# Filler products and later transposes at the start of a one-core transformer kernel

## The chip, the cores and the metric

One core of a Trainium2 chip runs the whole program. The metric is the device time of one execution in microseconds. Its five engines are TensorE (PE; PEld is its load of the stationary operand), VectorE (DVE), ScalarE (ACT), GpSimd (POOL) and SyncE (SP), which here only issues DMAs. Each engine takes its own instructions in the order in which the program lists them, and engines wait for each other at semaphores.

## What is computed

Two layers of one kind and one layer of another, on 256 rows of width 2048. The part that runs first, and the only one in which the change lies, is the product of the memory with its key and value weights:

```
kv = jnp.einsum('bmd,dn->bmn', mem, w_mem_kv)      # mem 256 x 2048, w_mem_kv 2048 x 1024 per layer
k_mem, v_mem = jnp.split(kv, 2, axis=-1)
```

Everything behind it is alike in kind: projections of x, attention of three sorts, an output projection, layer norm; then a second block with a convolution and a wide feed-forward part.

## The kernel before

All weights pass once through TensorE, in numbered blocks of 512 KB (g = 0, 1, ...; a ring of four buffers each for `raw`, `high`, `low`). A block is loaded into `raw` by SP (line 1854), rounded to `high` in the type fp32r (ACT, line 920; for block 0 alone DVE, line 1401), and the remainder `low = raw - high` is formed (DVE, line 492; later partly POOL). SP loads block g + 4 when `low` of block g is there. `weight_block` (line 640) then makes two passes: the high pass multiplies `high` with the high and low part of the activations, the low pass multiplies `low` with the high part. Even blocks of a chunk take the high pass first, odd ones the low pass first. For the first chunk ("mk", 0, 0), blocks 0 to 3, the high pass is 8 products of 512 columns (line 675) and the low pass 8 of 256 columns (line 690).

The activations of the memory must be transposed first. Four DMAs of 512 KB bring `mem` into `x_nat` (line 1860; SP issues them alternately with raw blocks 0 to 3). Eight units u = 0 to 7 ("memT", u) are transposed, each by four transposes of 128x128 into one of two banks `tb` (line 608); `mem_unit(u)` waits for its DMA (two units to each), and for its bank, which is free when unit u - 2 has left it. ACT then writes the unit's high part (line 925, `unit_high`), and DVE its low part (line 1296, `unit_low`, which counts up `xt_ready`). Block b reads units 2b and 2b + 1.

The order of the three engines at the start is written out by hand. TensorE: units 0 and 1; then for b = 0, 1, 2, ...: units 2b + 2 and 2b + 3 (up to 7), then block b (lines 819 to 827). ACT: units 0 to 3, rounding of block 1, units 4 and 5, rounding of block 2, units 6 and 7, rounding of block 3, then blocks 4 and on. DVE: rounding of block 0, units 0 and 1, `low` of block 0, units 2 and 3, `low` of block 1, units 4 and 5, `low` of block 2, units 6 and 7, `low` of block 3. POOL loads `x` over the memory in `x_nat` once unit 7 is transposed and block 1 is done (line 1883). TensorE transposes `x` (units "xT") behind blocks 9, 11, ..., 23, and goes on to layer 0 at block 30.

Of the kernel before, what the change touches and what calls it, by code (L numbers as in the profile page):

```python
# [39 lines left out]
P = 128  # L40
# [189 lines left out]
def build(nc, a, out):  # L230
    by, chunk_at, acc_users = plan(a)
    with ExitStack() as ctx:
# [3 lines left out]
        def sem(name):  # L236
            return ctx.enter_context(nc.semaphore(name))
# [17 lines left out]
        sc = sb("sc", [P, 2, ST, S])  # L255
# [89 lines left out]
        def vec(name, n):  # L345
# [20 lines left out]
            cum_ready decay_ready rel_ready rel_used hi_ready xt_ready var_ready std_ready nmr_ready  # L366
            norm_ready aff_ready sum_ready sq_ready xres_ready rs_ready rt_ready vg2_ready qk2_ready
            sig_ready vraw_ready hT_ready conv_step low_pool yc_ready csq_ready cn_ready silu_ready ch_ready ct_ready
            relu_ready fsq_ready fin_ready out_done dve_done norm_dve rows_half mw_landed mw_high mw_low mw_ready csum_ready""".split()
        (ident_landed, tables_landed, rows_landed, rowp_landed, rowf_landed, high_ready,  # L370
         low_ready, block_used, s_full, o_full, m_ready, e_ready, r_ready, p_ready, pt_ready, y_ready,
         yhi_ready, yt_ready, kq_ready, v_ready, g_ready, rot_ready, nar_ready, flog_in, flog_e, flog_ln,
# [1 line left out]
         hi_ready, xt_ready, var_ready, std_ready, nmr_ready, norm_ready, aff_ready, sum_ready, sq_ready,  # L374
         xres_ready, rs_ready, rt_ready, vg2_ready, qk2_ready, sig_ready, vraw_ready, hT_ready,
         conv_step, low_pool, yc_ready, csq_ready, cn_ready, silu_ready, ch_ready, ct_ready, relu_ready,
         fsq_ready, fin_ready, out_done, dve_done, norm_dve, rows_half, mw_landed, mw_high, mw_low, mw_ready, csum_ready) = (sem(n) for n in names)
        mem_landed, x_landed = ([sem(f"{n}_landed{i}") for i in range(4)] for n in ("mem", "x"))
        raw_landed = [sem(f"raw_landed{i}") for i in range(RING)]
        t_full = [sem(f"t_full{i}") for i in range(2)]  # L380
# [117 lines left out]
        def _(pe):  # L498
# [113 lines left out]
            def operands_ready(c, i):  # L612

                k, first = c.name, c.nk * i // 2 + c.nk // 2
                if k[0] in ("mk", "mv"):
                    pe.wait_ge(xt_ready, first)
                elif k[0] == "mw":
                    pe.wait_ge(mw_low, i + 1)
                elif k[0] == "fv" and k[2] == 0:
                    pe.wait_ge(hi_ready, 8 + 8 * k[1] + first)  # L620
                elif k == ("v2", 0):
                    pe.wait_ge(hi_ready, 24 + first)
                elif k in (("f1", 0, 0), ("f1", 0, 1)):
                    pe.wait_ge(xt_ready, 32 + first - (0 if i % 2 else 1))
                elif k[0] in ("o", "oa", "ob", "f2") and k[-1]:

                    pass
                elif k[0] == "o":

                    pe.wait_ge(yt_ready, 16 * k[1] + HF + HM + (2 * i - 4 if 3 <= i < 6 else 0))  # L630
                elif k[0] == "oa":
                    pe.wait_ge(yt_ready, 32 + 2 * i + 2)
                elif k[0] == "ob" and i == 0:
                    pe.wait_ge(yt_ready, 32 + H2)
                elif k[0] == "ob":
                    pe.wait_ge(ct_ready, i)
                elif k[0] == "f2":
                    pe.wait_ge(yt_ready, 40 + 8 * k[1] + i + 1)

            def weight_block(g, rows=(0, 1), between=None):  # L640

                c, i = chunk_at[g]
                k = c.name
                outs = [accs(c)[:, s, :] for s in range(2)]
                if i == 0 and c.acc >= 2:
                    acc_released(acc_users[c.acc - 2])
                vhs, vls, both = (yh, yl, yhl) if k[0] in ("mk", "mv", "o", "oa", "ob", "f2") else (xh, xl, None)
                if k[0] == "mw":
                    vhs, vls = mwh, mwl
                operands_ready(c, i)  # L650

                wh, wl = part(high, g), part(low, g)
                tiles = [(t, c.kt0 + c.nk * i + t, s) for t in range(c.nk) for s in rows[:len(outs)]]

                xl_last = k[0] == "fv" and k[2] == 0 or k == ("v2", 0)

                def low_rows(stop):

                    pe.wait_ge(xt_ready, (24 if k[0] == "v2" else 8 + 8 * k[1]) + c.nk * i // 2 + c.nk // 2)
                    for t, kt, s in tiles:  # L660
                        ins = pe.matmul(outs[s], vls[:, kt, s * P:s * P + P], wh[:, t, :], start=False,
                                        stop=stop and t == c.nk - 1)
                    return ins

                def with_high(start, stop):
                    pe.wait_ge(high_ready, g + 1)
                    for t, kt, s in tiles:
                        if k in (("f1", 0, 0), ("f1", 0, 1)) and (t, s) == (2, rows[0]):
                            pe.wait_ge(xt_ready, 32 + c.nk * i // 2 + c.nk // 2)
                        first, last = start and t == 0, stop and t == c.nk - 1  # L670
                        at = slice(s * P, min(s * P + P, c.width if c.flipped else S))
                        vh, vl = vhs[:, kt, :], vls[:, kt, :]
                        if c.flipped:
                            vhl = both[:, :, kt, :] if both is not None else flat(xhl[:, kt])
                            ins = pe.matmul(acc[:, 2 * (c.acc % 2) + s, :], wh[:, t, at], vhl, start=first, stop=last)  # L675
                        elif xl_last:
                            pe.matmul(outs[s], vh[:, at], wh[:, t, :], start=first, stop=False)
                        else:
                            pe.matmul(outs[s], vh[:, at], wh[:, t, :], start=first, stop=False)  # L679
                            ins = pe.matmul(outs[s], vl[:, at], wh[:, t, :], start=False, stop=last)  # L680
                    return None if xl_last else ins

                def with_low(stop):
                    low_taken(pe, g)
                    for t, kt, s in tiles:
                        last = stop and t == c.nk - 1
                        at = slice(s * P, min(s * P + P, c.width if c.flipped else S))
                        vh = vhs[:, kt, :]
                        if c.flipped:
                            ins = pe.matmul(acc[:, 2 * (c.acc % 2) + s, S:2 * S], wl[:, t, at], vh, start=False, stop=last)  # L690
                        else:
                            ins = pe.matmul(outs[s], vh[:, at], wl[:, t, :], start=False, stop=last)  # L692
                    return ins

                if xl_last:
                    if i % 2:
                        with_low(False)
                        with_high(False, False)
                    else:
                        with_high(i == 0, False)  # L700
                        with_low(False)
                    ins = low_rows(i == c.n - 1)
                elif c.blocks.index(g) % 2:
                    with_low(False)
                    if between:
                        prob_transposes(*between)
                    ins = with_high(False, g == c.blocks[-1])
                else:
                    with_high(g == c.blocks[0], False)
                    if between:  # L710
                        prob_transposes(*between)
                    ins = with_low(g == c.blocks[-1])
                if 1 in rows:
                    ins.then_inc(block_used, 1)
                elif g == c.blocks[-1]:
                    ins.then_inc(rows_half, 1)
# [30 lines left out]
            def prob_transposes(l, kind, h):  # L747

                j = job_no(l, kind, h)
                pe.wait_ge(p_ready, j + 1)  # L750
                t = t_begin(("P", j))
                blocks = [(0, 0), (1, 0), (0, 1), (1, 1)] if kind == "mem" else [(0, 0), (1, 0), (1, 1)]
                for n, (s, kk) in enumerate(blocks):
                    ins = pe.transpose(t[:, n * P:n * P + P], sc[:, j % 2, s, kk * P:kk * P + P], ident)
                t_end(ins, ("P", j))
# [60 lines left out]
                transpose_unit(("memT", u), x, 256 * u)  # L816


            pe.wait_ge(ident_landed, 16)
            mem_unit(0)  # L820
            mem_unit(1)
            for b in range(MEM_SLOTS):

                for u in (2 * b + 2, 2 * b + 3):
                    if u < 8:
                        mem_unit(u)
                weight_block(b)
                if 8 <= b < 24 and b % 2 == 1:
                    u = (b - 8) // 2
                    pe.wait_ge(x_landed[u // 2], 16)  # L830
                    transpose_unit(("xT", u), x, 256 * u)
# [433 lines left out]
        def _(dve):  # L1265
# [123 lines left out]
            def attention(l, b, table):  # L1389
# [7 lines left out]
                if b in table:  # L1397
                    max_of_scores(l, *table[b])

            dve.wait_ge(raw_landed[0], landed[0])  # L1400
            dve.tensor_copy(part(high, 0), part(raw, 0)).then_inc(high_ready, 1)
            for u in range(8):
# [560 lines left out]
```

## Time and profile before

| | us |
|---|---|
| median of three runs | 2153.55 (2152.66 to 2155.40) |
| the profiled execution, device time | 2152.28 |
| its span, first to last instruction | 2150.3 |
| TensorE busy | 2126.1, 99% of the span |
| VectorE, ScalarE, GpSimd busy | 1299.4, 1104.6, 400.0 |
| granted TensorE clock, mean | 0.999 |

The device time exceeds the span by 2 us. The table says that TensorE has work nearly all the time; what it does not say is where the some 24 us without work lie, and at which speed the products of the first microseconds ran. The granted clock is a column of the profile: 1.00 is 2.4 GHz, 0.50 is 1.2 GHz.

### The profile page before, as it was taken

What the parts mean: (1) busy time and instruction counts of PE and PEld (TensorE: products, weight loads), DVE (VectorE), ACT (ScalarE), POOL (GpSimd) and SP (SyncE); (2) the same over time, 40 slices, a digit from 0 to 9 for tenths busy, and PEclk for the clock granted to TensorE, in tenths of its full rate; (3) what the DMA queues carried; (4) which work ended last, traced back from release to release, by engine and by line L of the source; (5) the groups of instructions that cost most, each with busy time, mean ns of one, the idle gap of its engine ahead of it and who ended that gap; (6) DMA issues with size and microseconds to landing.
All of it is one profiled execution on the core that took longest, in us unless ns stands there. A gap on an engine that the chain in (4) does not pass through costs nothing. (4 is left out here: it accounts for less than half of the span.)

```text
span 2150.3 us, 29235 instructions
## 1 busy us (share of the span) xinstructions
PE 2126.1 (99%) x11604; PEld 1842.0 (86%) x11604; DVE 1299.4 (60%) x1884; ACT 1104.6 (51%) x1541; POOL 400.0 (19%) x173
## 2 busy tenths in 40 slices
PE   8999999999999999999999999999999999999998
PEld 7888888888988888888888888888888888888886
DVE  5554448765577447856578678766555555555555
ACT  4444554454465565555455455656435534544543
POOL 0000333441000233442006876000000000000000
PEclk9999999999999999999999999999999999999999
DMA  8676545656676654665656655646666666666654
GB/s 278 195 189 187 165 139 168 185 165 190 184 214 186 172 155 149 181 171 174 189 177 204 187 178 159 213 137 206 193 192 190 190 192 193 189 195 189 192 190 146
DMA packets 325031, 395.17 MB, mean 184 GB/s; under 512 B 20848, under 2 KB 252912, under 8 KB 324128
## 3 DMA queue, kind: packets, MB, share of 16 engines
q1 hardware_dynamic: 323104, 383.21, 59.4%
q0 software_dynamic: 1792, 10.10, 1.3%
q8 instruction: 92, 1.51, 0.3%
q14 instruction: 43, 0.35, 0.1%
HBM read 391.16 MB, written 2.10 MB: 183 GB/s over the span
## 5 line engine op out<-in xcount | busy, mean ns | idle before, releaser
L920 ACT ACTIVATE high<-raw 128x1024 fp32r<-128x1024 f32 (+2 forms) x732 | 762.8, 1046 | 771.2 <-PE acc L675 198.3
L492 DVE TENSOR_TENSOR low<-raw,high 128x1024 fp32r<-128x1024 f32 (+2 forms) x577 | 708.1, 1229 | 612.3 <-ACT high L920 609.5
L675 PE MATMUL acc<-xhl,high 128*128 128x512 f32 x3200 | 767.0, 391 | 1.2 <-issue 1.2
L675 PEld LDWEIGHTS acc<-xhl,high 128*128 128x128 f32 x3200 | 587.4, 188 | 115.3 <-issue 2.0
L492 POOL TENSOR_TENSOR low<-raw,high 128x1024 fp32r<-128x1024 f32 x156 | 391.7, 2516 | 715.3 <-ACT high L920 715.1
L690 PE MATMUL acc<-xhl,low 128*128 128x256 f32 x3200 | 436.5, 286 | 1.0 <-DVE xhl L1778 0.7
L690 PEld LDWEIGHTS acc<-xhl,low 128*128 128x128 f32 x3200 | 414.4, 191 | 16.9 <-DVE xhl L1778 1.1
L679 PE MATMUL acc<-high,yhl 128*128 128x512 f32 (+1 forms) x1036 | 380.1, 373 | 1.2 <-DVE work L1704 0.6
L680 PE MATMUL acc<-high,yhl 128*128 128x512 f32 (+1 forms) x1036 | 378.8, 372 | 0.0
L692 PE MATMUL acc<-low,yhl 128*128 128x512 f32 (+1 forms) x1036 | 242.0, 374 | 0.2
L679 PEld LDWEIGHTS acc<-high,yhl 128*128 128x128 f32 x1036 | 195.2, 188 | 35.8 <-DVE work L1704 1.0
L680 PEld LDWEIGHTS acc<-high,yhl 128*128 128x128 f32 x1036 | 195.2, 188 | 33.8
L692 PEld LDWEIGHTS acc<-low,yhl 128*128 128x128 f32 x1036 | 182.9, 189 | 33.7 <-DVE yhl L1387 1.0
L1286 DVE TENSOR_TENSOR acc<-acc,cross 128x512 f32<-128x512 f32 x103 | 71.5, 694 | 57.9 <-ACT cross L940 57.7
L1668 DVE SCALAR_TENSOR_TENSOR tb<-work,params,tb 128x256 f32<-128x256 f32 x232 | 93.5, 480 | 0.0
L952 ACT ACTIVATE sc<-sc,small 128x128 f32<-128x128 f32 x64 | 28.6, 448 | 94.3 <-DVE small L1362 94.2
L679 PE MATMUL acc<-high,xhl 128*128 128x512 f32 (+2 forms) x224 | 73.7, 341 | 0.1
L680 PE MATMUL acc<-high,xhl 128*128 128x512 f32 (+2 forms) x224 | 73.1, 339 | 0.0
L692 PE MATMUL acc<-low,xhl 128*128 128x512 f32 (+2 forms) x320 | 72.7, 360 | 0.0
L940 ACT ACTIVATE cross<-acc 128x512 f32<-128x512 f32 x104 | 60.4, 581 | 1.9 <-PE acc L675 1.9
L692 PEld LDWEIGHTS acc<-low,xhl 128*128 128x128 f32 x320 | 53.7, 188 | 8.5 <-issue 1.3
L679 PEld LDWEIGHTS acc<-high,xhl 128*128 128x128 f32 x224 | 42.3, 189 | 5.2 <-issue 0.7
(224 smaller groups left out, 1321.4 us busy)
## 6 DMA issues: line engine op xcount, KB each, us to landing
raw<-in_w_in SPq DMA_DIRECT2D x328, 512.0 KB, 3.8
raw<-in_w_ff SPq DMA_DIRECT2D x256, 512.0 KB, 4.2
raw<-in_w_out SPq DMA_DIRECT2D x91, 512.0 KB, 4.4
raw<-in_w_mem_kv SPq DMA_DIRECT2D x32, 512.0 KB, 4.9
raw<-in_w_in SPq DMA_DIRECT2D x16, 256.0 KB, 2.7
raw<-in_w_out SPq DMA_DIRECT2D x10, 256.0 KB, 2.8
x_nat<-in_mem SPq DMA_DIRECT2D x4, 512.0 KB, 7.7
x_nat<-in_x POOLq DMA_DIRECT2D x4, 512.0 KB, 6.5
```

The source lines that it names most:

```text
L492: eng.tensor_tensor(part(low, g), part(raw, g), part(high, g).bitcast(F32), ALU.subtract).then_inc(ready, 1)
L675: ins = pe.matmul(acc[:, 2 * (c.acc % 2) + s, :], wh[:, t, at], vhl, start=first, stop=last)
L679: pe.matmul(outs[s], vh[:, at], wh[:, t, :], start=first, stop=False)
L680: ins = pe.matmul(outs[s], vl[:, at], wh[:, t, :], start=False, stop=last)
L690: ins = pe.matmul(acc[:, 2 * (c.acc % 2) + s, S:2 * S], wl[:, t, at], vh, start=False, stop=last)
L692: ins = pe.matmul(outs[s], vh[:, at], wl[:, t, :], start=False, stop=last)
L920: act.activation(part(high, g), part(raw, g), ACT.Copy).then_inc(high_ready, 1)
L940: act.activation(cross, crosses(c), ACT.Copy).then_inc(cross_ready, 1)
L952: ins = act.activation(sc[:, j % 2, s, 0:n], src, ACT.Exp, bias=nmx[:, r:r + 1], accum_out=rs[:, r:r + 1])
L1286: dve.tensor_tensor(out, accs(c), cross, ALU.add).then_inc(folded, 1)
L1668: ins = dve.scalar_tensor_tensor(out=cv[:, ct, :] if tap == TAPS - 1 else sums_at, in0=src, scalar=w, in1=sums_at, op0=ALU.mult, op1=ALU.add)
```

## The change

Four edits, all in the order of TensorE's first instructions, and one instruction on DVE.

1. DVE's first instruction is now a memset of a corner of `sc` (128x128, f32) to 1.0, which counts up a new semaphore `spin_ready`. TensorE waits for it and makes 12 products of that corner with itself into `sbank`, whose contents nobody reads, before it waits for the identity and the memory.
2. Eight more such products stand between unit 1 and block 0.
3. The units 2b + 2 and 2b + 3 are no longer ahead of block b but between its two passes, for b = 0, 1, 2.
4. In chunk ("mk", 0, 0) the odd blocks, which take the low pass first, wait at their beginning only for the high parts of their units (`hi_ready`), and for the low parts (`xt_ready`) ahead of the high pass.

The order on ACT, POOL and SP is unchanged, and so is that on DVE behind the memset.

```diff
...
@@ -612,7 +612,9 @@
             def operands_ready(c, i):
 
                 k, first = c.name, c.nk * i // 2 + c.nk // 2
-                if k[0] in ("mk", "mv"):
+                if k == ("mk", 0, 0) and i % 2:
+                    pe.wait_ge(hi_ready, first)
+                elif k[0] in ("mk", "mv"):
                     pe.wait_ge(xt_ready, first)
                 elif k[0] == "mw":
                     pe.wait_ge(mw_low, i + 1)
@@ -637,7 +639,7 @@
                 elif k[0] == "f2":
                     pe.wait_ge(yt_ready, 40 + 8 * k[1] + i + 1)
 
-            def weight_block(g, rows=(0, 1), between=None):
+            def weight_block(g, rows=(0, 1), between=None, units=()):
 
                 c, i = chunk_at[g]
                 k = c.name
@@ -704,11 +706,17 @@
                     with_low(False)
                     if between:
                         prob_transposes(*between)
+                    for u in units:
+                        mem_unit(u)
+                    if k == ("mk", 0, 0):
+                        pe.wait_ge(xt_ready, c.nk * i // 2 + c.nk // 2)
                     ins = with_high(False, g == c.blocks[-1])
                 else:
                     with_high(g == c.blocks[0], False)
                     if between:
                         prob_transposes(*between)
+                    for u in units:
+                        mem_unit(u)
                     ins = with_low(g == c.blocks[-1])
                 if 1 in rows:
                     ins.then_inc(block_used, 1)
@@ -816,15 +824,20 @@
                 transpose_unit(("memT", u), x, 256 * u)
 
 
+            def warm_up(count):
+
+                for _ in range(count):
+                    pe.matmul(sbank[:, 0:P], sc[:, 0, 0, 0:P], sc[:, 0, 0, 0:P], start=True, stop=True)
+
+            pe.wait_ge(spin_ready, 1)
+            warm_up(12)
             pe.wait_ge(ident_landed, 16)
             mem_unit(0)
             mem_unit(1)
+            warm_up(8)
             for b in range(MEM_SLOTS):
 
-                for u in (2 * b + 2, 2 * b + 3):
-                    if u < 8:
-                        mem_unit(u)
-                weight_block(b)
+                weight_block(b, units=(2 * b + 2, 2 * b + 3) if b < 3 else ())
                 if 8 <= b < 24 and b % 2 == 1:
                     u = (b - 8) // 2
                     pe.wait_ge(x_landed[u // 2], 16)
@@ -1397,6 +1410,7 @@
                 if b in table:
                     max_of_scores(l, *table[b])
 
+            dve.memset(sc[:, 0, 0, 0:P], 1.0).then_inc(spin_ready, 1)
             dve.wait_ge(raw_landed[0], landed[0])
             dve.tensor_copy(part(high, 0), part(raw, 0)).then_inc(high_ready, 1)
             for u in range(8):
```

## Rows read from the trace of the kernel before

**Rows 1.** Page of the whole run: span, and busy time of TensorE.
```profile
span 2150.3 us, 29235 instructions
...
PE 2126.1 (99%) x11604; PEld 1842.0 (86%) x11604; DVE 1299.4 (60%) x1884; ACT 1104.6 (51%) x1541; POOL 400.0 (19%) x173
```
**Rows 2.** Timeline of the start: start, length, engine, operation [idle before it <- releaser].
```profile
0.74 1.28 ACT L925 ACT_TABLE_LOAD   x1 [0.74 <-PEq L1957]
...
5.98 1.94 PE L608 MATMUL tb<-consts,x_nat 128*128 128x128 f32 x8 [5.98 <-DMA x_nat<-in_mem]
...
7.66 0.70 DVE L1401 CAST high<-raw 128x1024 fp32r<-128x1024 f32 x1 [7.66 <-DMA raw<-in_w_mem_kv]
...
8.27 1.28 DVE L1296 TENSOR_TENSOR yhl<-tb,yhl 128x512 fp32r<-128x512 f32 x2
...
9.10 1.94 PE L608 MATMUL tb<-consts,x_nat 128*128 128x128 f32 x8 [1.19 <-DVE yhl L1296]
...
10.69 3.62 PE L675 MATMUL acc<-yhl,high 128*128 128x512 f32 x8
...
14.16 1.11 PE L690 MATMUL acc<-yhl,low 128*128 128x256 f32 x8
...
15.11 1.04 PE L608 MATMUL tb<-consts,x_nat 128*128 128x128 f32 x8
...
15.90 1.20 PE L690 MATMUL acc<-yhl,low 128*128 128x256 f32 x8
...
16.44 1.29 DVE L1296 TENSOR_TENSOR yhl<-tb,yhl 128x512 fp32r<-128x512 f32 x2 [2.56 <-ACT yhl L925]
...
16.71 1.06 ACT L920 ACTIVATE high<-raw 128x1024 fp32r<-128x1024 f32 x1
...
16.94 2.01 PE L675 MATMUL acc<-yhl,high 128*128 128x512 f32 x8
...
17.81 1.22 DVE L492 TENSOR_TENSOR low<-raw,high 128x1024 fp32r<-128x1024 f32 x1
...
18.78 1.03 PE L608 MATMUL tb<-consts,x_nat 128*128 128x128 f32 x8
...
20.46 0.84 POOL L1883 DMA_DIRECT2D x_nat<-in_x  x1 [20.01 <-PE tb L608]
...
22.86 1.19 PE L690 MATMUL acc<-yhl,low 128*128 128x256 f32 x8 [0.27 <-DVE low L492]
```
**Rows 3.** The same timeline cut at 20.3 us, VectorE alone.
```profile
21.49 1.23 DVE L492 TENSOR_TENSOR low<-raw,high 128x1024 fp32r<-128x1024 f32 x1
```
**Rows 4.** DMA issues of the start; issue to landing up to 45 us, x_nat, then raw.
```profile
2.71 0.47 SPq L1854 DMA_DIRECT2D raw<-in_w_mem_kv  x1
...
4.76 1.55 SPq L1860 DMA_DIRECT2D x_nat<-in_mem  x1
...
DMA to landing us min/median/max: 4.4/6.8/9.9
...
DMA to landing us min/median/max: 3.4/6.0/9.8
```
**Rows 5.** Two plain f32 products at full speed, timeline of TensorE at 225 us.
```profile
225.23 0.39 PE L743 MATMUL sbank<-work 128*128 128x128 f32 x2
225.46 0.60 PE L744 MATMUL sbank<-work 128*128 128x256 f32 x2
```
**Rows 6.** VectorE's memset of a like size, from the groups by line.
```profile
L1681 DVE MEMSET work<- 128x240 f32 x1 | 0.3, 258 | 0.0
```
**Rows 7.** TensorE's waits from 25 us on, the first of eleven groups: total, times, longest.
```profile
PE acc L677 <- issue: 1.4, 2, 0.7
```
**Rows 8.** Last products (timeline), then stretches at the end: busy times, granted clock.
```profile
2141.11 0.39 PE L680 MATMUL acc<-high,yhl 128*128 128x512 f32 x1
...
2143.00:2144.00 1.00, 0.00 (x0) 0.00 (x0) 0.63 (x4) 0.40 (x3) 0.00 (x0) 0.97 0.59 199
2144.00:2145.00 1.00, 0.00 (x0) 0.00 (x0) 0.86 (x5) 0.00 (x0) 0.00 (x0) 0.50 0.00 0
```

## Prediction: what the change does to the time

> **What bounds the kernel now.** I read the page first: TensorE is busy for 2126.1 of 2150.3 us [rows 1], so only some 24 us can come from filling its gaps, and anything that makes it later by one microsecond makes the end later by one. I then read TensorE's waits: from 25 us on the largest group is 1.4 us, two waits of 0.7 [rows 7], released by work on the chip that shifts along with TensorE. No later wait on a fixed time is there to swallow a gain or a loss, so the question is at what time TensorE gets through blocks 0 to 3. For that I read the timeline of the first 24 us [rows 2].
>
> There the reader sees three things. TensorE does nothing until the memory lands at 5.98. Its products are slow at first: eight transposes take 1.94 us, with one alone 0.45, so they start 0.21 apart; at 18.78 eight take 1.03, or 0.11 apart. The first eight products of 512 columns need 3.62 us, the same eight at 16.94 need 2.01. From 14.16 on all is fast. So TensorE runs at its lower level (1.2 GHz) up to about 14.0 and at 2.4 GHz behind it, though it had begun at 5.98 and only paused for 1.19 us; the column of the granted clock shows 1.00 here all the same. And third: what feeds a block is a chain over three engines. The units' transposes at 15.11 are followed by their high parts and the rounding of block 2 on ACT (to 16.71 + 1.06 = 17.77), low parts on DVE (to 16.44 + 1.29 = 17.73), and `low` of block 2 (17.81 + 1.22 = 19.03), 3.9 us behind the transposes' start. The next chain runs from 18.78 to `low` of block 3 at 21.49 + 1.23 = 22.72 [rows 2, 3], and TensorE's low pass of block 3 starts at 22.86, 4.08 us behind the transposes' start, after a wait of 0.27. In the kernel before a whole pass or two lie between the transposes and the need for them, which covers the chain; that cover is what edit 3 changes.
>
> **Part by part.** *Memset and twelve fillers.* The engines begin at 0.74 [rows 2]. A memset of 128x240 took 0.26 us [rows 6]; one of 128x128 is taken at 0.1 to 0.26, so the fillers begin near 1.0. A plain f32 product of 128 columns is two records and 0.23 us at full speed (225.46 - 225.23, [rows 5]); at the lower level I estimate 0.43 (two records 0.21 apart) to 0.46. Twelve take 2.8 us at full speed and 5.1 to 5.5 at the lower: they end between 3.8 and 6.5, against the memory's landing at 5.98. At worst units 0 and 1 are 0.5 us late. That costs nothing: DVE cannot start on them before it has rounded block 0, whose data land at 7.66, and begins them at 8.27 and ends at 9.55 [rows 2]. So block 0 may start at about 9.6 (it waits for both low parts), against 10.69 before. DVE's memset lies in its idle 7.66 us.
>
> *Eight more fillers.* From units 0 and 1 (end 6.9 at full speed, 8.1 at the lower) they last 8 x 0.23 = 1.8 or 8 x 0.43 to 0.46 = 3.4 to 3.7: to 8.7 or to 11.8. In the first case they hide under DVE's work up to 9.55; in the second they hold block 0 back by 2.2. When does the clock rise? Before, it rose 3.3 us after the first product of block 0 and 8.0 us after the first transpose [rows 2]. Fillers from 1.0 on without a pause put that at 4.3 by the one distance and 9.0 by the other; at 9.0 the fillers would end at about 10.4. I take the first, since the fillers are products without a break; block 0 then starts at 9.6, with 0.8 as the upper end of the cost.
>
> *The moved transposes.* Durations at full speed, start to start: a high pass 18.78 - 16.94 = 1.84, eight transposes 15.90 - 15.11 = 0.79, a low pass 0.95 to 1.04 (14.16 to 15.11, 15.90 to 16.94) [rows 2]. Then: high pass of block 0 from 9.6 to 11.45; units 2 and 3 to 12.24 (both banks are free, and their memory landed by 9.1 [rows 2]); low pass of block 0 to 13.2. Block 1 begins with its low pass, which needs `low` of block 1; ACT rounds block 1 only behind units 2 and 3, so this is the chain of 4.08 us from 11.45: 15.53. TensorE stands still for 2.3 us. The raw blocks are there: block 1 was issued at 2.71, memory part 3 at 4.76, and the longest landings are 9.8 and 9.9 [rows 4], hence at most 12.5 and 14.7.
> Edit 4 takes away the wait for the low parts at the start of block 1 and 3. It is worth nothing, since `low` of the block follows the low parts on DVE and comes later anyway.
> Block 1: low pass to 16.57, units 4 and 5 to 17.36, high pass to 19.2. Block 2 starts with the high pass, which needs the rounding of block 2 and the low parts of unit 5: 2.66 and 2.62 us behind the transposes' start (17.77 and 17.73 less 15.11), so 19.23. TensorE goes on with no more than 0.15 of a wait: 19.35 to 21.2, units 6 and 7 to 22.0, low pass to 23.0. Block 3 wants `low` of block 3, again 4.08 behind the transposes: 21.2 + 4.08 = 25.28. A second stall of 2.3 us.
> Before, the same point, the start of the low pass of block 3, was at 22.86, with all units transposed in both kernels. **The sum is 25.28 - 22.86 = +2.4 us.** The early start (1.1) and the high pass at full speed (3.62 against 2.01 in length) are spent on two stalls of 2.3.
>
> *What moves with it.* ACT and DVE keep their order. SP loads block 5 when `low` of block 1 is there, at about 15.4, and block 7 when that of block 3 is there, at 25.1 instead of 22.72 [rows 3]; TensorE's use of either is as much later. POOL's load of `x` waits for unit 7 and block 1, so it goes from 20.46 [rows 2] to some 22.5; its first use is behind block 9. Both are hidden; if not, they cost a part of the same 2.4 us again.
>
> **Rivals.** *A, the clock falls in the stalls.* At the end of the trace the last product starts at 2141.11 and lasts 0.39; the granted clock is 0.97 of full over the microsecond from 2143.0 and 0.50 in the next [rows 8], so it fell some 2.4 us behind the last product. The stalls here are 2.3. For it: that nearness, and that before them stand eight transposes and a short pass. Against it: the engine comes back before the 2.4 us are over. Its price: if the level stays low for as long as the rise took behind block 0's first product, 3.3 us, the work in them is half, so 1.65 us per stall. One fall gives +4.1, both +5.7 (2159.3), which is slower than before by over 0.2%; only both together pass that bound.
> The Trainium skill ("TensorE: Matmul & The Clock Gate", Part 4) says that transposes do not count as work for the clock as other products do. By that rule the transposes ahead of each stall would not help to hold the clock, which speaks for this rival; the trace agrees in so far as the transposes from 5.98 on brought no rise, and products did.
>
> *B, the fillers do not raise the clock.* It stays low to 14.0 as before. Block 0 begins at 11.8 at the lower level, its high pass ends near 14.7, and all behind it is 3.2 later: +5.6, or 2159.1. Against it: twenty products without data waits are more than what raised it before. It decides only if the clock rises later than about 11.9.
>
> *C, the change does what it is shaped for.* If the chains did not bind (ACT or DVE ahead of what I count), TensorE would do 9.6 + 3 x 1.84 + 3 x 0.79 + 0.95 + 1.04 + 0.95 = 20.4, or -2.4 us: 2151.1. Against it: the chain's length comes twice out of the same trace, and the order on ACT puts each rounding behind the two units. This is the most that the edits can gain, and it does not reach -4.3 us.
>
> **How the numbers follow.** The bound of 0.2%, about what a measurement of this kernel can tell from no change, is 4.3 us. The sum stands against the profiled execution: 2152.28 + 2.4 = 2154.7; the median of the runs is 1.27 above that execution, so the predicted median is 2153.55 + 2.4 = 2156.0. Forecast (+1.0 to +3.6) 0.64; A with one fall 0.13, with both 0.10; B 0.04; C or a part of it 0.06; noise between medians and what I do not see, of either sign, 0.03. The time before scattered from -0.9 to +1.9 about its median. A range from 2153.0 to 2159.3 leaves out C and what lies beyond B. Faster by over 0.2%: 0.02. Slower by over 0.2%: 0.15, from A with both falls, B and a little noise. Within 0.2%: 0.83.
>
> **What would show it.** In the trace of the changed kernel: fillers from about 1.0; units 0 and 1 at 0.11 us per transpose; block 0 at 9.6 with products 0.23 apart; then two idle times of TensorE of some 2.3 us, released by DVE's `low` (line 492), ahead of the low passes of blocks 1 and 3; the latter at 25.3. I am wrong if the low pass of block 3 starts before 22.9 (the chains are shorter or covered), if passes behind a stall run at 0.45 per product (A), or if block 0 starts behind 11 (B).

## The result and the profile after

| | before | after |
|---|---|---|
| median of 12 runs, us | 2153.08 (2151.82 to 2156.24) | 2156.91 (2155.38 to 2159.11) |
| the profiled execution, us | 2152.28 | 2159.11 |
| its span, us | 2150.3 | 2157.1 |
| TensorE busy, us | 2126.1 | 2133.0 |
| granted TensorE clock, mean | 0.999 | 0.997 |

The ratio is 1.0019, with a 95% interval of 1.0012 to 1.0026. The kernel became slower by 3.8 us, which is within the 0.2% that counted as the same, and clear of no change at all. The profiled execution happens to be the longest of the twelve. It shows more than the median does, and its 6.8 us of extra span have to be read in pieces.

First the timeline of the start of the changed kernel (start, length, engine, line and operation; in brackets the idle time before it and its releaser), to be laid beside [rows 2]:

```profile
1.06 4.64 PE L830 MATMUL sbank<-sc 128*128 128x128 f32 x24 [1.06 <-DVE sc L1413]
...
6.04 1.06 PE L608 MATMUL tb<-consts,x_nat 128*128 128x128 f32 x8 [0.34 <-DMA x_nat<-in_mem]
...
6.94 1.95 PE L830 MATMUL sbank<-sc 128*128 128x128 f32 x16
...
8.04 1.28 DVE L1309 TENSOR_TENSOR yhl<-tb,yhl 128x512 fp32r<-128x512 f32 x2
...
9.38 2.11 PE L677 MATMUL acc<-yhl,high 128*128 128x512 f32 x8 [0.48 <-DVE yhl L1309]
...
11.33 1.03 PE L608 MATMUL tb<-consts,x_nat 128*128 128x128 f32 x8
...
12.12 1.20 PE L692 MATMUL acc<-yhl,low 128*128 128x256 f32 x8
...
12.93 1.06 ACT L933 ACTIVATE high<-raw 128x1024 fp32r<-128x1024 f32 x1
...
14.03 1.23 DVE L492 TENSOR_TENSOR low<-raw,high 128x1024 fp32r<-128x1024 f32 x1
...
15.40 1.19 PE L692 MATMUL acc<-yhl,low 128*128 128x256 f32 x8 [2.08 <-DVE low L492]
...
16.42 1.04 PE L608 MATMUL tb<-consts,x_nat 128*128 128x128 f32 x8
...
17.21 4.11 PE L677 MATMUL acc<-yhl,high 128*128 128x512 f32 x16
...
21.16 1.03 PE L608 MATMUL tb<-consts,x_nat 128*128 128x128 f32 x8
...
25.23 2.05 PE L692 MATMUL acc<-yhl,low 128*128 128x256 f32 x8 [2.09 <-DVE low L492]
...
27.07 4.53 PE L677 MATMUL acc<-yhl,high 128*128 128x512 f32 x16
...
31.44 2.08 PE L692 MATMUL acc<-yhl,low 128*128 128x256 f32 x16
```

Line 830 are the fillers (two records each, so 24 and 16). Block 0 starts at 9.38 and its eight products take 2.11 us. The low pass of block 1 stands behind a wait of 2.08, that of block 3, at 25.23, behind another of 2.09; both end with VectorE's `low`. The low pass of block 3 starts 25.23 - 22.86 = 2.37 us later than before.

The same start by stretches (columns: busy time and count of PE, PEld, DVE, ACT, POOL, then the granted clock, the DMA share and GB/s):

```profile
24.50:25.00 0.50, 0.00 (x0) 0.00 (x0) 0.50 (x2) 0.50 (x2) 0.00 (x0) 1.00 0.41 123
...
25.00:26.00 1.00, 0.77 (x3) 0.80 (x4) 1.00 (x2) 1.00 (x2) 0.00 (x0) 0.56 0.90 315
...
27.00:28.00 1.00, 1.00 (x5) 0.81 (x4) 1.00 (x2) 0.00 (x0) 0.00 (x0) 0.50 0.77 225
...
28.00:29.00 1.00, 1.00 (x5) 0.81 (x4) 0.49 (x1) 0.00 (x0) 0.00 (x0) 0.74 1.03 342
...
29.00:30.00 1.00, 1.00 (x6) 0.83 (x5) 0.00 (x0) 0.14 (x1) 0.00 (x0) 1.00 1.26 327
```

The granted clock falls to 0.50, the lower level, just before the second stall ends (a mean of 0.56 over the microsecond from 25 puts the fall at about 25.1), and comes back between 28 and 29. At the low passes of blocks 4 and 5 (31.44, before 27.55) the kernel is 3.89 us behind. The fall cost 3.89 - 2.37 = 1.5 us.

It stays at +3.9 up to 1428 us. The next loss is at the start of the wide feed-forward part. There TensorE waits until the normalised rows of `x` are ready and can be transposed (units "h2T"); the kernel before already keeps it busy in this wait with 32 products that nobody reads (`spin`, line 812). The lines show ACT's rounding of the second and third feed-forward block, TensorE's transposes "h2T" with the first products behind them, and the clock around these:

```profile
1427.99 1.06 ACT L933 ACTIVATE high<-raw 128x1024 fp32r<-128x1024 f32 x1 [0.40 <-DMA raw<-in_w_ff]
...
1430.82 1.06 ACT L933 ACTIVATE high<-raw 128x1024 fp32r<-128x1024 f32 x1 [1.76 <-DMA raw<-in_w_ff]
```
```profile
1435.51 1.45 PE L608 MATMUL tb<-consts,x_nat 128*128 128x128 f32 x8 [2.13 <-DVE x_nat L1664]
...
1438.12 3.65 PE L677 MATMUL acc<-xhl,high 128*128 128x512 f32 x8 [1.16 <-issue]
```
```profile
1438.00:1440.00 2.00, 1.88 (x5) 1.54 (x6) 2.00 (x5) 0.00 (x0) 0.00 (x0) 0.56 0.00 0
...
1440.00:1442.00 2.00, 2.00 (x9) 1.63 (x8) 2.00 (x3) 0.00 (x0) 0.00 (x0) 0.59 0.00 0
```

The third feed-forward block is rounded at 1430.82 against 1425.60 before, +5.2: it landed 1.3 us later than the shift of 3.9 explains. It was not issued late: SP issued the first five of these loads from 1422.4 to 1428.9, against 1418.5 to 1425.0 before. ACT's squares (line 1033), which the normalisation needs, stand behind that rounding, so VectorE's rows and TensorE's transposes come as much later. Before, the same places were

```profile
1425.60 1.06 ACT L920 ACTIVATE high<-raw 128x1024 fp32r<-128x1024 f32 x1 [0.46 <-DMA raw<-in_w_ff]
```
```profile
1430.30 1.45 PE L608 MATMUL tb<-consts,x_nat 128*128 128x128 f32 x8 [0.84 <-DVE x_nat L1650]
...
1432.91 2.08 PE L675 MATMUL acc<-xhl,high 128*128 128x512 f32 x8 [1.17 <-issue]
```

with a wait of TensorE of 0.84 instead of 2.13. The clock fell again, not in the longer wait itself but behind it: it was still 1.00 up to 1438, through the eight transposes and a second wait of 1.16 that the kernel before has too, and fell at about 1438.2, just after the products had begun. Eight of 512 columns took 3.65 us instead of 2.08. From 1446 on the kernel is 6.8 behind, and stays so. The sum of the profiled execution is 2.4 (the two stalls, less what the fillers gave) + 1.5 (first fall) + 1.3 (late block) + 1.6 (second fall) = 6.8.

### The profile page after: what moved, and what is told of

It is laid out like the page before. It is cut to its first block and busy times, and to the rows that moved or that the text cites. A ratio compares the mean times of both kernels' runs of the same rounds, so it can differ in the third digit from the quotient of the medians.

```text
span 2157.1 us, 29318 instructions
## 1 busy us (share of the span) xinstructions
PE 2133.0 (99%) x11644; PEld 1849.0 (86%) x11644; DVE 1296.7 (60%) x1885; ACT 1104.3 (51%) x1541; POOL 399.6 (19%) x173
```

## The experiments

All were timed beside the kernel before; the medians of before were 2153.20 in the first group (fillers only, moves only, stalls filled, rounding ahead), 2153.00 in the second (no second fill, old wait, spin 40, fillers and spin 40) and 2153.32 in the third (the last three). Where a ratio stands in brackets, it is that of the whole sets of runs; it is close to the ratio of their means and can differ a little from that of the medians.

**Fillers only.**

```diff
-                weight_block(b, units=(2 * b + 2, 2 * b + 3) if b < 3 else ())
+                for u in (2 * b + 2, 2 * b + 3):
+                    if u < 8:
+                        mem_unit(u)
+                weight_block(b)
```
(Edit 4 is undone too. The minus lines of this and the following diffs are those of the changed kernel.)

> Edits 1 and 2 alone: the 20 fillers, with the transposes where they were. Theory (the moved transposes make two stalls, the fillers alone gain): units 2 and 3 at about 8.8, block 0 at 9.8 at full speed, low pass of block 3 at about 20.4 against 22.86, so 2.5 us faster than before (about 2150.6) and no fall of the clock before 30 us. Rival (the loss of the change lies in the fillers or in a shift of later work by them): slower than before, as the whole change is.

TensorE's timeline: units 0 and 1, block 0, low pass of block 3.

```profile
6.34 1.07 PE L608 MATMUL tb<-consts,x_nat 128*128 128x128 f32 x8
...
9.82 2.10 PE L675 MATMUL acc<-yhl,high 128*128 128x512 f32 x8
...
20.44 1.19 PE L690 MATMUL acc<-yhl,low 128*128 128x256 f32 x8 [0.26 <-DVE low L492]
```

9.8 and 20.4 were expected. Median 2151.32, 1.9 below before (ratio 0.9991, 0.9982 to 1.0000, so only just told apart from no change). At the low pass of block 3 the gain is 22.86 - 20.44 = 2.4 us: the fillers gain; the loss of the change does not lie in them.

**Moves only.** The three lines of the fillers and the memset are taken out:

```diff
-            pe.wait_ge(spin_ready, 1)
-            warm_up(12)
...
-            warm_up(8)
...
-            dve.memset(sc[:, 0, 0, 0:P], 1.0).then_inc(spin_ready, 1)
```

> Edits 3 and 4 alone, without fillers and memset. Theory: block 0 starts at 9.6 at the lower clock level, which ends near 12.9; units 2 and 3 at 13.2, the two stalls of 2.1 us stand, low pass of block 3 at 27.0: +4.2 us against before, or 1.8 more than the whole change has at that point, and a fall of the clock in a stall on top in a part of the executions. Rival (the clock is what costs, the stalls are hidden later): no more than +2.

```profile
9.40 3.54 PE L677 MATMUL acc<-yhl,high 128*128 128x512 f32 x8 [1.57 <-DVE yhl L1306]
...
16.84 1.19 PE L692 MATMUL acc<-yhl,low 128*128 128x256 f32 x8 [2.08 <-DVE low L492]
...
26.68 1.18 PE L692 MATMUL acc<-yhl,low 128*128 128x256 f32 x8 [2.08 <-DVE low L492]
```

Block 0, then the low passes of blocks 1 and 3. Both stalls stand at the same length, 2.08 us, at whatever level the clock was before them, and block 3 is 3.8 us later than before. Median 2158.61, +5.4 (1.0024, 1.0014 to 1.0033). The moves alone lose more than the whole change: at block 3 the fillers give back 26.68 - 25.23 = 1.5 of it. The profiled execution is the fastest of its nine (2156.29) and shows no fall of the clock, so the 3.8 us are the stalls and the late clock alone; the median's other 1.6 us are not seen in it.

**Rounding ahead.** The change, with another order on ACT and DVE:

```diff
-                if u == 3:
+                if u == 1:
                     act.wait_ge(high_ready, 1)
-                if u % 2 and u > 1:
-                    round_block(u // 2)
+                if u % 2 and u < 7:
+                    round_block(u // 2 + 1)
...
-                if u % 2:
-                    low_block(u // 2)
+                if u == 1:
+                    low_block(0)
+                if u % 2 and u < 7:
+                    low_block(u // 2 + 1)
```

> The whole change, and on ACT and DVE the rounding and the low part of block b + 1 ahead of units 2b + 2 and 2b + 3, for b = 0 to 2. Theory (the order on ACT and DVE makes the stalls): the low pass of block 1 starts at about 13.2 instead of 15.4, that of block 3 at about 20.6, no stall over 0.5 us, 2.3 us faster than before (about 2150.8). Rival (the raw blocks land too late for it): block 1's stall stays over 1 us and the time stays at or above that of before.

```profile
12.41 2.21 PE L692 MATMUL acc<-yhl,low 128*128 128x256 f32 x16
...
19.89 2.20 PE L692 MATMUL acc<-yhl,low 128*128 128x256 f32 x16
```

The low passes of blocks 0 and 1 now run as one (16 products), and so do those of blocks 2 and 3. Both stalls are gone: the order on ACT and DVE made them. Median 2151.93, 1.3 below before (0.9996, 0.9987 to 1.0005), so not told apart from before. Some of the expected 2.3 is missing; in the profiled execution it went at 1430 us, where TensorE waited 2.5 us and the clock was at 0.50 from 1430 to 1436. The runs fall into two groups, six between 2150.22 and 2151.93 and four between 2153.93 and 2154.14, with one far off at 2677.22; the profiled one (2154.09) is in the upper group.

**Old wait.** Edit 4 undone: `operands_ready` waits for `xt_ready` in every block, and the wait ahead of the high pass is taken out.

> The whole change with the old wait: odd blocks of the first chunk wait for the low parts of their units at their beginning (edit 4 undone). Theory (the block's low comes later on VectorE than the units' low parts): low pass of block 1 at 15.4 and of block 3 at 25.2 as in the change, median the same within 0.5 us. Rival (the shorter wait is worth something): both later by up to 0.6 us each.

```profile
11.78 1.03 PE L608 MATMUL tb<-consts,x_nat 128*128 128x128 f32 x8
...
15.84 1.60 PE L690 MATMUL acc<-yhl,low 128*128 128x256 f32 x8 [2.08 <-DVE low L492]
```

From the transposes to the low pass of block 1 it is 4.06 us, against 15.40 - 11.33 = 4.07 in the change. Block 1 itself is 0.4 later, because block 0 had started as much later (9.82; units 0 and 1 at 6.48). Median 2156.70, +3.7. Edit 4 is worth nothing, as its place behind VectorE's order says. Block 3's low pass, though, came at 27.08 and not at the expected 25.2: here the clock fell behind the first stall (at about 16.4; it was 0.50 from 17 to 19), which cost 1.4 us on top of the 0.4.

**No second fill.**

```diff
-            warm_up(8)
```

> The whole change without the eight fillers between unit 1 and block 0. Theory (they stand in a wait for VectorE and cost nothing, the first twelve have raised the clock): TensorE idle from about 7.1 to 9.4, block 0 at 9.3 to 9.4 at full speed, low pass of block 3 at 25.2, median within 0.5 us of the change's, 3.4 to 4 us above before. Rival (the clock falls in the 2.3 us without work): block 0's products 0.45 us apart, 1.8 us more than the change at the low pass of block 1.

Block 0 in TensorE's timeline, and the granted clock around it:

```profile
9.40 3.65 PE L677 MATMUL acc<-yhl,high 128*128 128x512 f32 x8 [2.10 <-DVE yhl L1308]
```
```profile
8.00:10.00 2.00, 0.60 (x2) 0.50 (x3) 2.00 (x4) 0.00 (x0) 0.00 (x0) 0.90 1.09 372
...
10.00:12.00 2.00, 2.00 (x7) 1.52 (x6) 0.48 (x1) 0.00 (x0) 0.00 (x0) 0.50 1.07 363
...
12.00:14.00 2.00, 2.00 (x13) 1.70 (x12) 0.00 (x0) 0.44 (x1) 0.00 (x0) 0.75 1.07 373
```

My expectation failed. TensorE stood still for 2.10 us ahead of block 0, the clock fell about when it began again (a mean of 0.90 from 8 to 10), and the low pass of block 1 came at 16.99 instead of 15.40. Median 2158.17, +5.2 (1.0027, 1.0016 to 1.0038), against +3.8 (1.0012 to 1.0026) for the change. So in this execution the eight fillers cost nothing (block 0 starts at 9.40 without them, at 9.38 with them) and would have saved 1.6 us, by holding the clock; that the median gains as much is not shown, since the two intervals overlap. The clock fell a second time in this profile, at 1436.4, behind a wait of 1.28 us ahead of the transposes h2T, and was at 0.50 up to 1443, though no feed-forward block was late by more than 0.4 us there.

**Stalls filled.**

```diff
                 weight_block(b, units=(2 * b + 2, 2 * b + 3) if b < 3 else ())
+                if b in (0, 2):
+                    warm_up(8)
```

> The whole change, and eight more filler products (1.85 us) in each of the two stalls, ahead of blocks 1 and 3. Theory (the second stall lets the clock fall in some executions, 1.5 us each): low pass of block 3 still at 25.2, granted clock 1.00 from 0 to 30 us in the profile, median +2.4 against before, 1.4 less than the change. Rival (the extra over 2.4 us comes from elsewhere, a late DMA near 1430 us): median stays at +3.8.

```profile
13.08 1.95 PE L830 MATMUL sbank<-sc 128*128 128x128 f32 x16
...
15.32 1.19 PE L692 MATMUL acc<-yhl,low 128*128 128x256 f32 x8 [0.29 <-DVE low L492]
...
25.14 1.19 PE L692 MATMUL acc<-yhl,low 128*128 128x256 f32 x8 [0.30 <-DVE low L492]
```

The fillers fit in (0.29 and 0.30 of the stalls remain) and the clock was 1.00 from 0 to 30 us. Yet the median is 2157.14, +3.9 (1.0018, 1.0009 to 1.0027): as far as the median tells, the rival was right. The profiled execution had its loss at 1430 us: a feed-forward block landed late there too, TensorE waited 2.4, and the clock was at 0.50 from 1435 to 1441.

**Spin 40.** Cover for the other place, by eight more products in the wait before the transposes h2T:

```diff
-            spin(job_no(0, "ali", H2 - 1), 32)
+            spin(job_no(0, "ali", H2 - 1), 40)
```

> The whole change, and 40 instead of 32 spin products in the wait before the transposes h2T at about 1430 us (0.9 us more, where TensorE has no work for 0.8 us or more). Theory (of the 3.8 us, 2.4 arise at the start and the rest where a late DMA lengthens this wait and the clock falls in it): in the profile no granted clock under 1.00 around 1435, median 2.4 to 3.0 above before. Rival (the rest arises elsewhere or is all the DMA itself): median stays at +3.8.

```profile
15.63 1.89 PE L692 MATMUL acc<-yhl,low 128*128 128x256 f32 x8 [2.08 <-DVE low L492]
```
```profile
14.00:16.00 2.00, 0.37 (x2) 0.40 (x3) 1.41 (x2) 0.22 (x1) 0.00 (x0) 0.95 1.10 348
...
16.00:18.00 2.00, 2.00 (x12) 2.00 (x11) 0.00 (x0) 0.00 (x0) 0.00 (x0) 0.50 0.80 247
...
18.00:20.00 2.00, 2.00 (x10) 1.87 (x9) 0.73 (x2) 1.34 (x3) 0.00 (x0) 0.70 0.28 99
...
1432.00:1440.00 8.00, 6.70 (x46) 5.79 (x46) 6.93 (x18) 2.90 (x6) 0.00 (x0) 1.00 0.04 14
```

The last line shows the place at 1430 us undisturbed. But here the clock fell behind the first stall of the start: it was still 1.00 up to 15.8, when TensorE had already begun again (at 15.63), and low up to about 19. Median 2156.57, +3.6 (1.0019, 1.0010 to 1.0028): the rival's time, not the 2.4 to 3.0 that the theory wanted. This profiled execution and that of the old wait are typical ones, within 0.3 us of their medians. Their spans are 4.2 and 4.6 us longer than that of before, and at the low passes of blocks 4 and 5 they are already 4.1 and 4.2 behind (31.61 and 31.76 against 27.55): in them the loss lies at the start, stalls and one fall together.

**Both covers.** The edits of the last two together.

> The whole change with both covers: eight fillers in each of the two stalls, and 40 spin products at about 1430 us. Neither cover alone moved the median (3.9 and 3.6 above before). Theory (each site loses about 1 us on average, and with one covered the other still does): no granted clock under 1.00 before the last product in the profile, median 2.4 to 3.0 above before. Rival (the last 1.4 us come from neither site): median again 3.6 or more above.

```profile
1434.53 1.45 PE L608 MATMUL tb<-consts,x_nat 128*128 128x128 f32 x8 [1.21 <-DVE x_nat L1666]
...
1437.14 3.75 PE L677 MATMUL acc<-xhl,high 128*128 128x512 f32 x8 [1.17 <-issue]
```

Median 2156.41, +3.1, just outside what I expected, and its lowest run is 2155.47. But the ratio of the measurement is 1.0018 (1.0009 to 1.0027), as with either cover alone, and that is +3.8: no gain is shown. In the profile the theory was wrong on one point. A wait of 1.21 us was left in spite of the longer spin, then eight transposes and another 1.17 us of waiting, and the products behind ran at the lower level again (3.75 us). The second feed-forward block had come late (ACT waited 2.25 us for it). Eight spin products are not enough cover then.

**Fillers only and spin 40; before and spin 40.**

> Edits 1 and 2 alone (the fillers, transposes in their old place) and 40 spin products at about 1430 us. Theory: the start as with the fillers alone (low pass of block 3 at 20.4), and the highest runs, which that kernel had up to 3.3 us above its lowest, disappear: median 0.7 to 1 us below the fillers alone, 2.6 to 3 below before. Rival: same median as the fillers alone, 1.9 below before, or worse where the eight products overrun the wait.

> The kernel before with 40 instead of 32 spin products at about 1430 us. Theory (in the kernel before that wait is 0.8 us and the clock does not fall in it): median within 0.4 us of before. Rival (before loses there too, and so the cover would gain as much there): 0.8 us or more below.

The first: median 2150.88, 2.1 below before (0.9991, 0.9982 to 1.0000); its highest run is 2153.59, so the high ones did not disappear. (In its profile the memory landed late, at 6.67, and the low pass of block 3 came at 21.01 instead of 20.4.) The second: 2152.63, 0.7 below before, with an interval of 0.9988 to 1.0006. Neither settles anything: by these medians the spin is worth 0.2 to 0.7 us, less than the intervals.

**Fillers, other order, spin 40.**

> The fillers, the transposes in their old place, the rounding and low part of block b + 1 ahead of units 2b + 2 and 2b + 3 on ACT and DVE, and 40 spin products at about 1430 us. Theory (with the fillers TensorE itself is the bound of the start, but for 0.26 us ahead of block 3): low pass of block 3 at 20.2 to 20.4, median 2.1 to 2.5 below before, as without the other order. Rival (the order still hides a wait): more than 3 us below before.

```profile
13.44 1.23 PE L608 MATMUL tb<-consts,x_nat 128*128 128x128 f32 x8 [0.48 <-DVE yhl L1308]
...
20.03 2.07 PE L690 MATMUL acc<-yhl,low 128*128 128x256 f32 x16
```

The wait ahead of block 3 is gone (its low pass is the second half of the 16 products at 20.03, so at about 21.0), but units 4 and 5 now wait 0.48 us for VectorE's low part of unit 3, which stands behind `low` of block 1. It is no earlier than with the fillers alone. Median 2150.78, 2.5 below before (0.9989, 0.9981 to 0.9998): the fastest kernel of the study, though not told apart from the fillers alone, nor from fillers and spin 40.

## Why the prediction was right

The predicted 2156.0 stands against 2156.91, inside the range of 2153.0 to 2159.3; +2.4 against +3.8, within 0.2% as forecast. The path and the two stalls were right. The sum was 1.4 us short; a fall of the clock that it left out has that size in the executions where it was seen.

- *The fillers.* They began at 1.06, behind a memset of 0.17 us. Twelve took 4.6 us here and 4.35 to 5.5 elsewhere, so the clock rose some way between 4.3, which I took, and the end of the fillers; units 0 and 1 ran at 0.11 us a transpose in every profile with fillers. Their late end (units 0 and 1 could begin only at 6.34 with the fillers alone) and the memory's landing, which moved between 5.9 and 6.7 from profile to profile, shift block 0 by up to half a microsecond. I had called that free, and it was not quite: block 0 starts between 9.3 and 9.9, and at 10.41 once.
- *The eight fillers.* Cost nothing, as said. That they also earn something I had not seen; the profile of the kernel without them shows it.
- *The moved transposes.* The step on which the sum rests. Chain of 4.08 us from the transposes to the low pass: 4.07 here. Low pass of block 1 at 15.53 by the sum, 15.40 measured; block 2's high pass with a small wait (0.33 at the weight load) where I had 0.15; block 3 at 25.28 by the sum, 25.23 measured. Undoing the move alone, making it alone, and taking away its cause (the order on ACT and DVE) each gave the time at the low pass of block 3 that this chain says, within 0.4 us (20.44, 26.68, about 20.9).
- *Edit 4.* Nothing, measured as nothing.
- *Rival A, the clock falls in the stalls.* This is the term I mis-sized: the sum has it at nothing. The price was right: 1.5 us measured for 1.65. The chance was probably too low: I gave it 0.23, but of the profiles of the change and its four variants with two empty stalls (moves only, no second fill, old wait, spin 40), three show a fall at the end of one of them or just behind it, and the one without second fill shows it in the wait ahead of block 0. My reason against it, that the engine is back before the 2.4 us of [rows 8] are over, fell: in the change the clock dropped at about 25.1, only 2.0 us behind the last product (21.95 + 1.19 = 23.14, in TensorE's timeline), and with spin 40 and the old wait it dropped after TensorE had begun again. How much of the median this is stays open: with both stalls filled it was +3.9 as well. The rule of the Trainium skill ("TensorE: Matmul & The Clock Gate", Part 4), that transposes do not count for the clock as other products do, spoke for A, and the profiles agree with it so far as each fall at the start came where transposes, a short pass or nothing had gone before; no run here separates the transposes' part in it.
- *Rival B* did not occur: no profile has block 0 at the lower level but those without the first or the second fill.
- *Rival C* had the right size of what could be gained: -2.4 by the sum; block 3's high pass came 1.97 earlier with the rounding ahead, and its low pass 2.4 earlier with the fillers alone.
- *What I said of the rest of the kernel was too short.* I wrote that no later wait on a fixed time would swallow a gain or a loss, and that the waits from 25 us on are released by work on the chip. The row of [rows 7] says `issue`, that is, by nothing the profile shows, and the groups below it in the same list hold the 1.17 and the 0.84 us that stand at 1433 and 1430 above. No wait swallowed anything, but this place made something: at 1430 us TensorE waits for a chain that hangs on a block's landing, and in the profiles of the change, of the stalls filled and of the rounding ahead a block came late, the wait grew from 0.84 to between 2.1 and 2.5, and the clock fell in it or behind it. With both covers and without the second fill it fell behind waits of 1.21 and 1.28; with the fillers alone it did not, behind 1.21.

How the median's last 1.4 us divide between the falls at the start and the place at 1430 us is not settled. Each is shown in single executions (1.5, and 1.3 + 1.6 us). Covering the one, the other or both left the ratio where it was (1.0018, 1.0019 and 1.0018, against 1.0019 for the change), so that a cover gains anything is not shown; the cover at 1430 us failed in the one profile with both. Why the feed-forward block comes late in some kernels' profiles and not in that of before is open too: no run changed its landing alone.

## What to carry to other kernels

A transpose or load that is moved nearer to its user must be priced by the whole chain behind it, with what stands ahead of each link on its own engine: here the transposes lost the cover of a pass, and the two helping engines kept their old order. Before such a move, change the order on the helping engines, or leave the work where it was; the fillers alone were the gain. And a wait of 2 us is dear beyond its length, because what follows it may run at half speed.

## What the runs showed of the hardware that I had not expected

- The granted clock fell behind waits of TensorE as short as 2.1 us, in some executions and not in others of like kernels, and it could fall after work had begun again (15.8 us, with the first product at 15.63). In that execution the lower level lasted from about 15.8 to 19.2 us, by the means of the stretches shown, while TensorE worked nearly all the time.
- Two waits of 1.2 us with eight transposes between them came before a fall as well (both covers: 1.21 and 1.17 us, fall at 1436.2, ahead of the next product; no second fill: 1.28 and 1.16, fall at 1436.4), but not in every execution (fillers alone: 1.21 and 1.16, no fall).
- The first load's landing moved by 0.8 us from profile to profile (TensorE's first transposes at 5.86 to 6.67) with the same DMAs ahead of it.
